# FFN entry: the first three up-projection pairs on the un-normed residual, with rstd applied as their banks are read

## The chip, the cores and the metric

One Trainium2 chip, all 8 cores, one launch. The cores work independently: cores 0 to 6 take 147 rows each of a prompt of 1024, core 7 a sample of 64 rows with a past of 512; each carries two halo rows, so Q = 149 columns. The metric is the device time of the slowest core in microseconds. Line numbers (L1961) are those of the kernel before. In rows, PE is TensorE, PEld its weight loads, DVE VectorE, ACT ScalarE, POOL GpSimd, SPq the queue that issues the DMAs.

## The reference

One layer of a hybrid encoder: adaLN-modulated RMSNorm, three attention groups, an output projection added to the residual through a gate; then a second modulated RMSNorm and a gated MLP with a causal width-3 depthwise convolution; then a final norm. What matters here:

```
x  = x + g1 * (mixed @ w_o)                                   # residual, D = 1024
h  = rmsnorm(x, g_norm2) * (1 + sc2) + sh2                    # second norm
up = h @ w_up ;  a, b = up[:, :2816], up[:, 2816:]            # 22 + 22 tiles of 128 columns
conv = conv_b + w0*a[t-2] + w1*a[t-1] + w2*a[t]
x  = x + g2 * ((silu(conv) * b) @ w_down)
y  = rmsnorm(x, g_final)
```

rmsnorm multiplies each row (token) by one factor rstd = (mean(x^2) + eps)^-1/2. With scale2 = g_norm2 * (1 + sc2), one number per feature, h = (x * scale2) * rstd + sh2, so h @ w = rstd * ((x * scale2) @ w) + sh2 @ w.

## The kernel before

Activations lie feature-major: 128 features on the partitions, 8 feature tiles (k), tokens along the free axis. A product of one output tile is 8 fp32 matmuls (one per k) of a 128x128 weight tile with 149 or 147 columns; each leaves two matmul records in the trace. All weights come as chunks of 512 KB in one order of use through SP's queue (load_chunk, L771) into 19 slots; the FFN's loads start once PV2, the last attention product, is filled.

Every engine runs its own instruction list, written out at build time: TensorE goes through `USES` (from plan_uses: name, PSUM bank, engines that read it), the others through `STAGES` (plan_stages). Semaphore counts follow from these two lists: a product counts s_full; reading a bank counts s_readA (ScalarE) or s_readD (VectorE); a product that starts in a bank waits for the last reader of the bank's user before it (wait_bank_free).

Around the change TensorE's list is: wo0 to wo7 (output projection; six of them need only one last product by then, L1939), N2, then for each group of three tiles ua0 ub0 ua1 ub1 ua2 ub2, ua3 ub3 and so on (L1961), then MC5 (L1699), the down projection (L1580) and FS. The steps that the change touches:

- `wo` d: VectorE adds the gated product to the residual (L1535, reads PSUM), ScalarE squares it (L1198), GpSimd sums the squares of tiles 0 to 6 (L980).
- `N2`: TensorE sums the squares over partitions with two matmuls with ones (L1947 waits for GpSimd's sum, L1949 for the last square).
- `h2`: ScalarE makes rstd from N2 with Ln and Exp (L1015, L1017; rstd is `rb_c`); VectorE multiplies each of 8 tiles by scale2 and rstd (L1541); the shift is added on ScalarE for even k (L1203) and on VectorE for odd k (L1546).
- `ua0`: each of its 8 matmuls waits for its tile of h. Later products wait for weights and banks alone.
- `conv` g: ScalarE copies the three tiles of a from their bank (L1210); GpSimd does halo, taps and bias (L929 to L948).
- `u` g: ScalarE's silu (L1216), then VectorE multiplies it with the three tiles of b out of their bank (L1554).

Of the kernel before, what the change touches and what calls it, by code (L numbers as in the profile page):

```python
# [22 lines left out]
ALU = mybir.AluOpType  # L23
# [3 lines left out]
P = 128  # L27
D = 1024
KT = D // P
LP, LS, PAST = 1024, 64, 512  # L30
CORES, PROMPT_CORES = 8, 7
HALO = 2
# [101 lines left out]
def plan_uses():  # L134
    out = []

    def use(name, bank, readers):
        out.append((name, bank, readers))

    use("XS0", 4, "A")  # L140
    use("XS1", 5, "A")
    for j in range(KT):
        use(f"AR{j}", 7, "A")
        use(f"AC{j}", 7, "A")
    for c in range(2):
        for t in range(4):
            use(f"F{c}{t}", 4 * c + t, "A" if t < 2 else "D")
    use("LN0", 2, "A")
    use("LN1", 4, "A")
    use("T1_0", 1, "A")  # L150
    use("T1_1", 0, "A")
    for t in range(NT):
        use(f"T2_{t}", 2 + t % 2, "AD")
        if t >= 1:
            use(f"ST_{t - 1}", None, "")
        if t + 2 < NT:
            use(f"T1_{t + 2}", 1 - t % 2, "A")
        if t in (1, 4, 7):
            use(f"MC{2 + t // 3}", 5, "D")
    for j in range(3):  # L160
        use(f"zq{j}", 4, "A" if j == 2 else "")
    use("ST_7", None, "")
    use("STA", 6, "D")
    use("STB", 7, "D")
    for j in range(2):
        use(f"rq{j}", 0, "A" if j else "")
    use("SO", 2, "D")
    use("rkT", 6, "A")
    for j in range(2):
        use(f"sq{j}", 3, "A" if j else "")  # L170
    use("zs", 4, "A")
    for j in range(2):
        use(f"rg{j}", 1, "A" if j else "")
    rings = {"lo": (1, 2, 3, 0), "hi": (4, 5, 6, 7)}
    turns = dict.fromkeys(rings, 0)

    def ring_use(ring, name, readers):
        use(name, rings[ring][turns[ring] % len(rings[ring])], readers)
        turns[ring] += 1


    def keys(a, b):
        for n in range(a, b):
            ring_use("lo", f"UK{n}", "AD")

    ring_use("hi", "rot", "D")
    keys(0, 3)
    for t in range(2):
        for a in range(2):
            ring_use("hi", f"att{a}{t}", "D")  # L190
    keys(3, 6)
    ring_use("hi", "O", "A")
    keys(6, 8)
    ring_use("hi", "MEAN", "D")
    ring_use("lo", "UQ0", "AD")
    ring_use("hi", "VAR", "A")
    ring_use("lo", "UQ1", "AD")
    ring_use("lo", "UQ2", "AD")
    ring_use("lo", "KR0", "A")
    ring_use("lo", "KR1", "D")  # L200
    for t in range(NT):
        ring_use("lo", f"UV{t}", "AD"[t % 2])

    for step, banks in (x.split(":") for x in ATTENTION_PRODUCTS.split()):
        banks = [int(b) for b in banks]
        if step[:2] == "MT":
            for half, b in zip("ab", banks):
                use(f"MT{half}{step[2]}", b, "D")
        elif len(banks) == 2:
            for a, b in enumerate(banks):  # L210
                use(f"{step}{a}", b, "A" if step[0] == "S" and int(step[2]) < T_OWN else "D")
        else:
            by_scalar = step[:2] == "SC" and int(step[3]) < T_OWN
            use(step, banks[0], "" if step[:2] == "we" else "A" if by_scalar else "D")
    banks = {int(n[2:]): int(b) for n, b in WE_STEPS}
    banks[WO_EARLY] = (set(range(8)) - {*banks.values(), BANK_PV2}).pop()
    banks[WO_EARLY + 1] = banks[0]
    for d in range(KT):
        use(f"wo{d}", banks[d], "D")
    use("N2", banks[1], "A")  # L220
    for g, fs in enumerate(UP_GROUPS):
        for f in fs:
            use(f"ua{f}", g % 2, "A" if f == fs[-1] else "")
            use(f"ub{f}", 2 + g % 3, "D" if f == fs[-1] else "")
    use("MC5", 0, "D")
    for d, p in DOWN_ORDER:
        use(f"dn{d}.{p}", 5 + d % 3, "D" if p == 2 else "")
    use("FS", 0, "A")
    return out
# [240 lines left out]
def build(nc, I, O):  # L470
    ctx = ExitStack()
    with ctx:
        def sem(name):
            return ctx.enter_context(nc.semaphore(name))

        def sbuf(scope):
            return lambda name, shape, dt=F32: scope.enter_context(nc.sbuf_tensor(name, [P, *shape], dt))
# [27 lines left out]
        ada_scope = ExitStack()  # L505
        ada_raw = sbuf(ada_scope)("ada_raw", [2, 1024])
        ada_scope.close()
        zq_pair = keep("q_latents_and_squares", [2, 3, Q])
        zqs, zsq = zq_pair[:, 0], zq_pair[:, 1]
        sqT = keep("stick_queries", [2, Q])  # L510
# [53 lines left out]
        stick_scope.close()  # L564
        lat_hi = keep("latents_hi", [2, S], F32R)
        ring_b = keep("weights_b", [RING_B, 2, KT, P], F32R)
        tab = keep("query_tables", [N_TAB - TAB_AT["ret_mask"][1]])
        res = keep("residual", [KT, Q])
        second = ExitStack()
# [143 lines left out]
        s_shift = sem("shifted_scores_written")  # L713
        s_p = sem("probs_written")
        s_xn = sem("second_normed_written")
        s_h2n = sem("h2_even_written")
        s_h2odd = sem("h2_odd_written")
        s_conv = sem("conv_summed")
# [6 lines left out]
        def bank(name):  # L725
            return psum[:, BANK_OF[name], :]
# [10 lines left out]
        def wait_read(eng, name, by):  # L737

            eng.wait_ge(s_readA if by == "A" else s_readD, READ_NO[by][name] + 1)
# [128 lines left out]
        def _(pool):  # L868
# [52 lines left out]
            def conv_sums(g):  # L921
# [3 lines left out]
                a = a_ext[:, slot, 0:n]  # L925
                w = v("conv_w", 0, 3 * NF).rearrange("p (j f) -> p j f", j=3)[:, :, fs[0]:fs[0] + n]
                st = v("conv_state", 0, 2 * NF).rearrange("p (j f) -> p f j", j=2)[:, fs[0]:fs[0] + n]
                wait_read(pool, f"ua{fs[-1]}", "A")
                ch.link(pool.tensor_scalar(a[:, :, 0:HALO], a[:, :, 0:HALO], v("halo_kept"), None, ALU.mult))  # L929
                ch.link(pool.tensor_tensor(a[:, :, 0:HALO], a[:, :, 0:HALO], st, ALU.add))  # L930
                for j, at in enumerate((HALO + LS - 2, Q - 2)):
# [61 lines left out]
        def _(act):  # L993
# [46 lines left out]
            for what, i in STAGES:  # L1040
# [158 lines left out]
                elif what == "h2":  # L1199
# [2 lines left out]
                        act.wait_ge(s_xn, k + 1)  # L1202
                        act.activation(hn[:, k], hn[:, k], ACT.Identity, bias=mod[:, 24 + k:25 + k]).then_inc(s_h2n, 1)  # L1203
                    act.preload_act_table_set("silu_and_others")
                elif what == "conv":
                    n, hs = f"ua{UP_GROUPS[i][-1]}", len(UP_GROUPS[i])
                    wait_filled(act, n)
                    if i >= 2:
# [18 lines left out]
        def _(dve):  # L1227
# [55 lines left out]
            for what, i in STAGES:  # L1283
# [247 lines left out]
                elif what == "wo":  # L1531
# [2 lines left out]
                    dve.wait_ge(s_res, 16)  # L1534
                    dve.scalar_tensor_tensor(out=res[:, i], in0=bank(n)[:, 0:Q], scalar=mod[:, 16 + i:17 + i],  # L1535
                                             in1=res[:, i], op0=ALU.mult, op1=ALU.add).then_inc(s_readD, 1)
                elif what == "h2":
                    dve.wait_ge(s_rb, 6)
                    for k in range(KT + 1):
# [8 lines left out]
                elif what == "u":  # L1548
                    fs, slot = UP_GROUPS[i], i % 2
                    hs, n = len(fs), f"ub{fs[-1]}"  # L1550
                    wait_filled(dve, n)
                    dve.wait_ge(s_silu2, i + 1)
                    src = bank(n)[:, 0:hs * Q].rearrange("p (f q) -> p f q", f=hs)[:, :, HALO:Q]
                    dve.tensor_tensor(u[:, fs[0]:fs[0] + hs], src, conv[:, slot, 0:hs], ALU.mult).then_inc(s_readD, 1)  # L1554
                elif what == "down":
# [11 lines left out]
        def _(pe):  # L1567
# [119 lines left out]
            for name, _, _ in USES:  # L1687
# [262 lines left out]
                elif name[:2] in ("ua", "ub"):  # L1950
# [6 lines left out]
                    w = raw_slots[RAW[CH[name]][0]]  # L1957
                    for k in range(KT):
                        if name == "ua0":
                            pe.wait_ge(s_h2odd if k % 2 else s_h2n, k // 2 + 1)  # L1960
                        ins = pe.matmul(out[:, Q * j + at:Q * j + Q], w[:, P * k:P * k + P], hn[:, k, at:],  # L1961
                                        start=(k == 0), stop=(k == KT - 1))
                    ins.then_inc(s_full, 1)
                elif name[:2] == "dn":
# [147 lines left out]
```

## Time and profile before

| | us |
|---|---|
| two runs: median (lowest to highest) | 495.21 (461.37 to 529.06) |
| the profiled execution, device time | 459.93 |
| its span on the slowest core (core 3) | 457.9 |
| spans of all cores | 454.6 to 457.9 |
| TensorE busy in the span | 428.7 |

The profiled execution lies beside the lower of the two runs; its span and the 2.0 us around it are what the rows below add up to. Times in the rows count from the start of the span.

### The profile page before, as it was taken

How to read it: one execution, taken by the hardware profiler on the slowest of the kernel's cores; microseconds unless marked ns; L12 is line 12 of the kernel's file. 1: busy time of each engine (PE TensorE's matmuls, PEld its weight loads, DVE VectorE, ACT ScalarE, POOL GpSimd, SP SyncE). 2: the span in 40 equal slices, each digit the busy share in tenths (PEclk: the TensorE clock that was granted, in tenths of full speed). 3: DMA queues.
4: the chain of work that ended last, by engine and by line, in shares of the span. 5: the costliest groups of instructions: out<-in, count | busy, mean ns of one | idle time of the engine just before them, and what ended most of it. 6: DMA issues, size and time to landing. Idle time of an engine off the chain costs nothing.

```text
span 457.9 us, 7130 instructions; the slowest of 8 cores (454.6 to 457.9 us)
## 1 busy us (share of the span) xinstructions
PE 428.7 (94%) x2884; PEld 379.8 (83%) x2884; DVE 198.9 (43%) x307; ACT 142.4 (31%) x269; POOL 131.0 (29%) x230
## 2 busy tenths in 40 slices
PE   0588999999999999999999999997999999999994
PEld 0136777799989889879877889997999999999994
DVE  2535456985462561475357787463002322100001
ACT  2634445731010021434396954213000000021111
POOL 1200000067475650102221210020455566670001
PEclk9999999999999999999999999998999999999998
DMA  7999693427662549681300000059999999999001
GB/s 196 342 342 303 196 323 116 165 73 217 227 197 73 186 143 325 208 242 57 127 1 1 0 1 2 1 165 311 333 344 340 300 349 345 317 329 346 20 1 53
DMA packets 26991, 87.18 MB, mean 190 GB/s; under 512 B 3152, under 2 KB 4432, under 8 KB 26960
## 3 DMA queue, kind: packets, MB, share of 16 engines
q1 hardware_dynamic: 26960, 86.74, 58.5%
q8 instruction: 23, 0.38, 0.3%
q14 instruction: 8, 0.07, 0.1%
HBM read 85.35 MB, written 1.38 MB: 189 GB/s over the span
## 4 chain that ended last, share of the span: by engine, by line
PE 89%; ACT 3%; DMA 3%; SPq 2%; DVE 1%; issue 1%; DVEq 0%
PE psum L1961 20%; PE psum L1719 15%; PE psum L1580 14%; PE psum L1646 7%; PE psum L1588 5%; PE psum L1883 4%; PE psum L1914 4%; DMA ada_over_h<-in_ada 3%; PE psum L1650 3%; PE psum L1939 3%; PE psum L1623 2%; PE psum L1857 1%; PE psum L1699 1%; PE psum L1810 1%; PE psum L1862 1%; PE psum L1926 1%
## 5 line engine op out<-in xcount | busy, mean ns | idle before, releaser
L1961 PE MATMUL psum<-h,raw_weights_c 128*128 128x147 f32 (+1 forms) x512 | 67.2, 293 | 1.8 <-ACT h L1203 1.8
L1961 PEld LDWEIGHTS psum<-h,raw_weights_c 128*128 128x128 f32 x512 | 66.6, 193 | 2.2 <-issue 2.0
L1719 PE MATMUL psum<-weights_a,h_hi 128*128 128x288 f32 (+1 forms) x256 | 66.4, 348 | 0.0
L1719 PEld LDWEIGHTS psum<-weights_a,h_hi 128*128 128x128 f32 x256 | 44.1, 188 | 5.1 <-issue 0.5
L1719 PE MATMUL psum<-weights_a,h_lo 128*128 128x288 f32 (+1 forms) x128 | 44.0, 344 | 0.0
L1256 DVE SCALAR_TENSOR_TENSOR ada_sums<-ada_raw,silu_c,ada_sums 128x512 f32<-128x512 f32 x42 | 34.3, 858 | 17.8 <-DMA ada_raw<-in_ada 17.6
L880 POOL TENSOR_TENSOR rope_cos_part<-rope_inputs,rope_slots 128x128 f32<-128x128 f32 (+1 forms) x32 | 12.9, 423 | 95.8 <-ACT rope_inputs L1102 75.7
L1646 PE MATMUL psum<-h_hi,weights_a 128*128 128x512 f32 x128 | 37.7, 417 | 2.3 <-ACT h_hi L1072 2.3
L1554 DVE TENSOR_TENSOR u<-psum,conv_sums 128x441 f32<-128x441 f32 (+1 forms) x8 | 4.6, 580 | 69.4 <-ACT conv_sums L1216 69.4
L1580 PE MATMUL psum<-u,raw_weights_c 128*128 128x147 f32 x268 | 34.1, 288 | 0.0
L1580 PEld LDWEIGHTS psum<-u,raw_weights_c 128*128 128x128 f32 x268 | 33.8, 189 | 0.0
L1646 PEld LDWEIGHTS psum<-h_hi,weights_a 128*128 128x128 f32 x128 | 23.7, 196 | 11.9 <-issue 4.2
L1719 PEld LDWEIGHTS psum<-weights_a,h_lo 128*128 128x128 f32 x128 | 24.0, 188 | 2.6
L980 POOL TENSOR_TENSOR residual_squares<-residual_squares 128x149 f32<-128x149 f32 (+1 forms) x12 | 5.5, 462 | 70.9 <-ACT residual_squares L1198 36.7
L1596 PE MATMUL psum<-x_squares,ones 128*128 128x512 f32 x8 | 8.3, 1135 | 15.2 <-DVE x_squares L1281 15.2
L1883 PE MATMUL psum<-mla_queries,mla_keys 128*128 128x149 f32 x128 | 20.8, 299 | 1.0 <-DVE mla_probs L1475 0.8
L1216 ACT ACTIVATE conv_sums<-conv_sums 128x441 f32<-128x441 f32 (+1 forms) x8 | 4.3, 542 | 53.7 <-POOL conv_sums L948 53.7
L1883 PEld LDWEIGHTS psum<-mla_queries,mla_keys 128*128 128x128 f32 x128 | 17.5, 189 | 4.1 <-ACT mla_probs L1185 1.7
L1650 PE MATMUL psum<-h_lo,weights_a 128*128 128x512 f32 x64 | 20.3, 399 | 0.0
L1239 DVE TENSOR_TENSOR weights_a<-raw_weights_a,weights_a 128x1024 fp32r<-128x1024 f32 (+1 forms) x11 | 12.7, 1150 | 16.7 <-ACT weights_a L1010 16.6
L1558 DVE SCALAR_TENSOR_TENSOR residual<-psum,mod,residual 128x147 f32<-128x147 f32 x8 | 3.0, 371 | 37.5 <-PE psum L1580 37.5
L1596 PEld LDWEIGHTS psum<-x_squares,ones 128*128 128x128 f32 x8 | 2.1, 317 | 18.3 <-issue 12.4
(251 smaller groups left out, 804.6 us busy)
## 6 DMA issues: line engine op xcount, KB each, us to landing
raw_weights_c<-in_w SPq DMA_DIRECT2D x47, 512.0 KB, 15.2
raw_weights_a<-in_w SPq DMA_DIRECT2D x26, 512.0 KB, 8.7
ada_raw<-in_ada SPq DMA_DIRECT2D x26, 512.0 KB, 4.1
raw_weights_b<-in_w SPq DMA_DIRECT2D x17, 512.0 KB, 9.9
x_slots<-in_x SPq DMA_DIRECT2D x4, 1024.0 KB, 12.5
ada_over_h<-in_ada SPq DMA_DIRECT2D x8, 512.0 KB, 16.1
ada_late<-in_ada SPq DMA_DIRECT2D x8, 512.0 KB, 12.8
ada_over_weights<-in_ada SPq DMA_DIRECT2D x6, 512.0 KB, 17.4
```

Source lines behind the costliest of these rows:

```text
L880: pool.tensor_tensor(a4[:, :, a], x4[:, :, a], cos.unsqueeze(1).broadcast_to([P, heads, half]), ALU.mult)
L1239: dve.tensor_tensor(lo[:, 0:n], raw_slots[RAW[i][0]][:, 0:n], hi[:, 0:n].bitcast(F32), ALU.subtract)\
L1256: ins = dve.scalar_tensor_tensor(out=total, in0=w, scalar=silu_c[:, k:k + 1], in1=total, op0=ALU.mult, op1=ALU.add)
L1580: ins = pe.matmul(out, raw_slots[RAW[i][0]][:, P * k:P * k + P], moving(k), start=(first and k == 0), stop=(last and k == n - 1))
L1588: ins = pe.matmul(out, w, a, start=(first and k == 0 and j == 0), stop=(last and k == len(pairs) - 1 and j == 2))
L1646: pe.matmul(bank(f"F{c}{t}"), w[:, P * t:P * t + P], h_hi[:, k, cols], start=(k == 0 and j == 0), stop=False)
L1650: ins = pe.matmul(bank(f"F{c}{t}"), hi[:, P * t:P * t + P], h_lo[:, k, cols], start=False, stop=(k == KT - 1))
L1719: ins = pe.matmul(dst, x[:, k, cols], weights(part, k), start=(k == 0 and j == 0), stop=(k == KT - 1 and j == 2))
L1883: ins = pe.matmul(out[:, Q * j:Q * j + Q], kT[:, h, P * t:P * t + P], qT[:, h], start=True, stop=True)
L1914: ins = pe.matmul(out[:, Q * j:Q * j + Q], w, probs[:, g % 2, t, j], start=(t == 0), stop=(t == NT - 1))
L1939: ins = pe.matmul(out[:, 0:Q], w[:, P * k:P * k + P], mix[:, k], start=(fresh and k == 4), stop=(k == 3))
L1961: ins = pe.matmul(out[:, Q * j + at:Q * j + Q], w[:, P * k:P * k + P], hn[:, k, at:], start=(k == 0), stop=(k == KT - 1))
```

## The change

ua0, ub0, ua1, ub1, ua2 and ub2 multiply `h_raw` = residual * scale2, without rstd and shift. h_raw has 150 columns: the last holds the shift sh2 (mod 24 to 31), so column 150 of each product is sh2 @ w. VectorE writes h_raw in stage `wo`, one more instruction behind each residual, and the shift column once. N2 stands behind ua0 and ub0 in TensorE's list and takes bank 5. ua3 is now the product that waits for h. The first a group is read by VectorE: a copy of the three shift sums, a multiply with rstd out of the bank, an add of the sums; GpSimd waits for that. The first b group gets the same three steps ahead of its multiply with silu. h_raw lies over query tables that attention has read by then; b_first and shift_sums lie over buffers of earlier stages. DMAs, their order and their waits stay as they are.

```diff
 plan_uses
-    use("N2", banks[1], "A")
     for g, fs in enumerate(UP_GROUPS):
         for f in fs:
-            use(f"ua{f}", g % 2, "A" if f == fs[-1] else "")
+            use(f"ua{f}", g % 2, ("D" if g == 0 else "A") if f == fs[-1] else "")
             use(f"ub{f}", 2 + g % 3, "D" if f == fs[-1] else "")
+            if f == 0:
+                use("N2", 5, "A")
 GpSimd, conv_sums
-                wait_read(pool, f"ua{fs[-1]}", "A")
+                if g == 0:
+                    pool.wait_ge(s_afirst, 1)
+                else:
+                    wait_read(pool, f"ua{fs[-1]}", "A")
 ScalarE
-                elif what == "conv":
+                elif what == "conv" and i:
 VectorE, stage wo, behind the residual
+                    if i == 0:
+                        wait_filled(dve, "PV2")
+                        dve.tensor_copy(h_raw[:, :, Q:Q + 1], mod[:, 24:32].unsqueeze(2))
+                    wait_read(dve, n, "D")
+                    dve.tensor_scalar(h_raw[:, i, 0:Q], res[:, i], scale2[:, i:i + 1], None, ALU.mult).then_inc(s_hraw, 1)
+                elif what == "conv" and i == 0:
+                    wait_filled(dve, "ua2")
+                    dve.wait_ge(s_rb, 6)
+                    sums = bank("ua2")[:, 0:3 * Q + 3].rearrange("p (f q) -> p f q", f=3)
+                    ch.link(dve.tensor_copy(shift_sums[:, 0].unsqueeze(2), sums[:, :, Q:Q + 1]))
+                    dve.tensor_tensor(a_ext[:, 0], sums[:, :, 0:Q], rb_c[:].unsqueeze(1).broadcast_to([P, 3, Q]), ALU.mult)\
+                        .then_inc(s_readD, 1)
+                    wait_read(dve, "ua2", "D")
+                    dve.tensor_tensor(a_ext[:, 0], a_ext[:, 0], shift_sums[:, 0].unsqueeze(2).broadcast_to([P, 3, Q]), ALU.add)\
+                        .then_inc(s_afirst, 1)
 VectorE, stage u
+                    if i == 0:
...
+                        ch.link(dve.tensor_copy(shift_sums[:, 1].unsqueeze(2), sums[:, :, Q:Q + 1]))
+                        ch.link(dve.tensor_tensor(b_first[:], sums[:, :, HALO:Q], ... rb_c ..., ALU.mult))
+                        ch.link(dve.tensor_tensor(b_first[:], b_first[:], ... shift_sums[:, 1] ..., ALU.add))
+                        dve.tensor_tensor(u[:, 0:3], b_first[:], conv[:, slot, 0:hs], ALU.mult).then_inc(s_readD, 1)
+                        continue
 TensorE
                         if name == "ua0":
+                            pe.wait_ge(s_hraw, k + 1)
+                        if name == "ua3":
                             pe.wait_ge(s_h2odd if k % 2 else s_h2n, k // 2 + 1)
-                        ins = pe.matmul(out[:, Q * j + at:Q * j + Q], w[:, P * k:P * k + P], hn[:, k, at:],
+                        x, width = (h_raw, Q + 1) if f < 3 else (hn, Q)
+                        ins = pe.matmul(out[:, width * j + at:width * j + width], w[:, P * k:P * k + P], x[:, k, at:],
```

## Rows read from the trace of the kernel before

**Rows 1.** The page, busy time and 40 slices (PEclk: granted TensorE clock in tenths).
```profile
PE 428.7 (94%) x2884; PEld 379.8 (83%) x2884; DVE 198.9 (43%) x307; ACT 142.4 (31%) x269; POOL 131.0 (29%) x230
...
PEclk9999999999999999999999999998999999999998
```

**Rows 2.** Chain of work that ended last: start, us, engine, what, line, instructions.
```profile
314.83 90.19 PE psum L1961 x698
...
406.70 44.39 PE psum L1580 x352
```

**Rows 3.** Timeline, TensorE, N2 to ua0: start, duration, instructions, [idle before <- releaser].
```profile
310.52 0.41 PE L1947 MATMUL psum<-residual_squares,ones 128*128 128x149 f32 x2
311.51 0.52 PE L1949 MATMUL psum<-residual_squares,ones 128*128 128x149 f32 x2 [0.57 <-ACT residual_squares L1198]
313.83 6.34 PE L1961 MATMUL psum<-h,raw_weights_c 128*128 128x149 f32 x33 [1.80 <-ACT h L1203]
...
314.83 15.24 PEld L1961 LDWEIGHTS psum<-h,raw_weights_c 128*128 128x128 f32 x107 [0.23 <-DVE h L1546]
```

**Rows 4.** Stretches, core 3: length, busy PE PEld DVE ACT POOL, granted clock, DMA.
```profile
39.00:42.00 3.00, 1.72 (x17) 1.05 (x10) 2.42 (x4) 1.92 (x4) 0.00 (x0) 1.00 0.91 232
...
310.50:319.90 9.40, 7.03 (x39) 6.39 (x38) 3.66 (x13) 4.02 (x8) 0.00 (x0) 0.82 1.00 318
319.90:405.00 85.10, 85.10 (x677) 85.10 (x675) 15.58 (x22) 7.55 (x14) 49.32 (x69) 1.00 1.00 332
```

**Rows 5.** The same view, core 0, around the same place.
```profile
308.00:322.00 14.00, 11.64 (x76) 11.02 (x75) 3.90 (x14) 4.34 (x9) 0.76 (x2) 0.88 1.00 320
```

**Rows 6.** Instructions of L1961: ns min/median/max, first and last start.
```profile
L1961 PE MATMUL psum<-h,raw_weights_c x482: 286/288/293, 319.6 to 404.7; 128*128 128x147 f32 x81, 128*128 128x149 f32 x80
```

**Rows 7.** The same view, VectorE lines L1535 and L1546.
```profile
L1535 DVE SCALAR_TENSOR_TENSOR residual<-psum,mod,residual x8: 360/364/374, 305.4 to 310.7; 128x149 f32<-128x149 f32 x8
...
L1546 DVE TENSOR_SCALAR h<-h,mod x4: 292/297/298, 313.7 to 315.9; 128x149 f32<-128x149 f32 x4
```

**Rows 8.** Timeline, VectorE and GpSimd, ahead of and in the output projection.
```profile
302.01 1.09 DVE L1525 RECIPROCAL gate_sigmoid_and_q_rstd<-psum 64x149 f32<-64x149 f32 x1
303.13 0.32 DVE L1527 TENSOR_TENSOR mixed<-psum,gate_sigmoid_and_q_rstd 64x149 f32<-64x149 f32 x1
305.38 1.77 DVE L1535 SCALAR_TENSOR_TENSOR residual<-psum,mod,residual 128x149 f32<-128x149 f32 x6 [1.93 <-PE psum L1939]
...
306.48 2.65 POOL L980 TENSOR_TENSOR residual_squares<-residual_squares 128x149 f32<-128x149 f32 x5 [36.25 <-ACT residual_squares L1198]
```

**Rows 9.** Instructions of L1564 (VectorE) and of L980 and L990 (GpSimd).
```profile
L1564 DVE TENSOR_TENSOR y<-y,residual_rstd x2: 621/896/1172, 453.2 to 453.8; 128x441 f32<-128x441 f32 x2
...
L980 POOL TENSOR_TENSOR residual_squares<-residual_squares x12: 440/448/502, 306.5 to 446.5; 128x149 f32<-128x149 f32 x6, 128x147 f32<-128x147 f32 x6
...
L990 POOL TENSOR_TENSOR y<-y,residual_rstd x1: 1187/1187/1187, 453.3 to 453.3; 128x294 f32<-128x294 f32 x1
```

**Rows 10.** SP's issues of the chunks of ua0 and of ub0, and their landing.
```profile
L771 SPq DMA_DIRECT2D raw_weights_c<-in_w x1: 429/429/429, 301.4 to 301.4; - x1
...
DMA to landing us min/median/max: 7.3/7.3/7.3
...
L771 SPq DMA_DIRECT2D raw_weights_c<-in_w x1: 1327/1327/1327, 301.9 to 301.9; - x1
...
DMA to landing us min/median/max: 9.4/9.4/9.4
```

**Rows 11.** Timeline, ScalarE and VectorE, from N2 to the last tile of h.
```profile
312.07 0.39 ACT L1015 ACTIVATE residual_rstd<-psum,eps 128x149 f32<-128x149 f32 x1 [0.61 <-PE psum L1949]
...
315.87 0.30 DVE L1546 TENSOR_SCALAR h<-h,mod 128x149 f32<-128x149 f32 x1
```

**Rows 12.** Instructions of L1210 and L1554, the reads of the a and b banks.
```profile
L1210 ACT ACTIVATE ffn_a<-psum x8: 295/545/546, 326.2 to 403.1; 128x447 f32<-128x447 f32 x7, 128x149 f32<-128x149 f32 x1
...
L1554 DVE TENSOR_TENSOR u<-psum,conv_sums x8: 312/618/619, 334.4 to 410.7; 128x441 f32<-128x441 f32 x7, 128x147 f32<-128x147 f32 x1
```

More of the change, by code:

```diff
@@ L507, in build @@
         ada_scope.close()
+        first_scope = ExitStack()
+        b_first, shift_sums = sbuf(first_scope)("b_first", [3, OWN]), sbuf(first_scope)("shift_sums", [2, 3])
+        first_scope.close()
         zq_pair = keep("q_latents_and_squares", [2, 3, Q])
@@ L566, in build @@
         ring_b = keep("weights_b", [RING_B, 2, KT, P], F32R)
+        raw_scope = ExitStack()
+        h_raw = sbuf(raw_scope)("h2_unnormed", [KT, Q + 1])
+        raw_scope.close()
         tab = keep("query_tables", [N_TAB - TAB_AT["ret_mask"][1]])
@@ L715, in build @@
         s_xn = sem("second_normed_written")
+        s_hraw = sem("second_unnormed_written")
+        s_afirst = sem("first_a_written")
         s_h2n = sem("h2_even_written")
@@ L1552, in _ @@
                     dve.wait_ge(s_silu2, i + 1)
+                    if i == 0:
+                        sums = bank(n)[:, 0:3 * Q + 3].rearrange("p (f q) -> p f q", f=3)
+                        ch.link(dve.tensor_copy(shift_sums[:, 1].unsqueeze(2), sums[:, :, Q:Q + 1]))
+                        ch.link(dve.tensor_tensor(b_first[:], sums[:, :, HALO:Q],
+                                                  rb_c[:, HALO:Q].unsqueeze(1).broadcast_to([P, 3, OWN]), ALU.mult))
+                        ch.link(dve.tensor_tensor(b_first[:], b_first[:],
+                                                  shift_sums[:, 1].unsqueeze(2).broadcast_to([P, 3, OWN]), ALU.add))
+                        dve.tensor_tensor(u[:, 0:3], b_first[:], conv[:, slot, 0:hs], ALU.mult).then_inc(s_readD, 1)
+                        continue
                     src = bank(n)[:, 0:hs * Q].rearrange("p (f q) -> p f q", f=hs)[:, :, HALO:Q]
```

## The prediction

> **What bounds the kernel now.** I read the page first: TensorE is busy for 428.7 us, 94% of the span, and the other engines for less than half of it [rows 1]. So only time in which TensorE stands still, or runs slowly, is to be had. The row of the granted clock has two slices below 9 [rows 1]: the last, where TensorE's work is over, and the 28th (309 to 320 us), where the output projection ends and the up-projection begins. The chain of waits has TensorE in one piece from 314.83 us over all up-projections (90.19 us), and the down projection as another piece of 44.39 us [rows 2]. The stretch from 319.9 to 405 has TensorE busy for all of its 85.10 us at clock 1.00, 677 records [rows 4]: 0.126 us from record to record, 2.01 us for a chunk of 16. Nothing but TensorE's own rate bounds that stretch, so what is saved ahead of it arrives at the end, as long as weights and banks keep up.
>
> Then I looked at the place in TensorE's timeline. The first sum of squares starts at 310.52, the second waits 0.57 us for the last square, ua0 waits 1.80 us for h, and a weight load inside ua0 waits 0.23 us for the next tile [rows 3]. Together 2.60 us stand still. Behind it the clock falls: over 310.5 to 319.9 the mean grant is 0.82, where the next stretch has 1.00 [rows 4], that is some 3.4 us at 1.2 GHz instead of 2.4 GHz. I asked for one window over the same place on every core: all eight read 0.88 over 308 to 322, as core 0 does [rows 5], and (1 - 0.88) x 14 = 1.7 us agrees with (1 - 0.82) x 9.4 = 1.7 us. So the wait costs twice: standing still, then running slowly.
>
> **The change part by part.**
>
> *The gap on TensorE (gain).* Afterwards ua0 and ub0 stand where the gap was, and N2 runs between ub0 and ua1 with its squares long written. (a) Idle time: 0.57 + 1.80 + 0.23 = 2.60 us [rows 3]. (b) Clock: 1.7 us [rows 4], if no stop brings it down. (c) At each of the three stops TensorE also loses the tail of a matmul, which takes 0.288 us [rows 6] where the next follows after 0.126 us: 3 x 0.162 = 0.49 us. Sum 4.8 us. Check against the stretch itself: it is 9.40 us long and holds 36 records (4 of N2, 32 of ua0 and ub0), which at 0.126 take 4.54 us; 4.86 us are lost there.
>
> *The 150th column (loss).* 6 products of 16 records, one column more each, at 0.126 us / 149 = 0.85 ns: 0.08 us. Forms of 147 and 149 columns share one range of 286 to 293 ns [rows 6], so no jump is in sight. Net gain 4.7 us.
>
> *The 8 multiplies that write h_raw (hidden).* VectorE gets, behind each residual (0.364 us), a multiply like L1546 (0.297 us) [rows 7] that waits for it. The price of that wait: a reciprocal of 1.09 us from 302.01 ends at 303.10, and the multiply that needs it starts at 303.13 [rows 8], so 0.03 us. A pair takes 0.69 us, and the next residual queues behind it. (The new wait for PV2 is one that VectorE has already passed.) Before, six residuals came from 305.38 in 1.77 us [rows 8]; now six pairs and the shift column (a copy of 8 numbers, under 0.3 us by the 149 numbers of L1546, and above nothing; I take 0.16) last to 305.38 + 0.16 + 4.14 = 309.7. The seventh pair ends at 310.4. The last residual cannot start before 310.7 [rows 7], so the last tile of h_raw is there at 311.4. TensorE needs it with ua0's 15th record, 310.52 + 14 x 0.126 = 312.3. The cover is 0.9 us; past that, ua0 stands still at its last tile. ScalarE's squares and GpSimd's sum of them come up to 1.5 us later than before, but N2 is now asked for at 310.52 + 4.1 = 314.6, some 3 us later.
>
> *GpSimd beside those multiplies.* GpSimd adds squares at the same time, five of them within 2.65 us [rows 8], 0.448 us each [rows 9]. That the two engines can hold each other up the trace shows at the end: of VectorE's two equal multiplies of y one takes 0.621 and the other 1.172 us, while GpSimd's own of 1.187 us runs from 453.3 [rows 9]. Bounds for the change: nothing held, 311.4 as above; or each of six adds holds a multiply for all of its length, 6 x 0.448 = 2.7 us, and h_raw ends at 305.38 + 0.16 + 8 x 0.69 + 2.7 = 313.8, which stops ua0 for 1.5 us. An add starts some 0.45 us behind the end of its residual (the first at 306.48 [rows 8], its residual done near 306.0) and so meets only the last 0.2 us in front of the next multiply: six times that is 1.0 to 1.2 us, against a cover of 0.9. I take 0 to 0.3 us and count it as nothing. The Trainium skill, "SBUF — State Buffer", section "Who interferes with whom", speaks against this part of the change: a multiply by a per-partition number from SBUF to SBUF may use the port pair that GpSimd owns too, and whichever starts second stands until the first is done. The trace agrees for y (1.172 against 0.621 us); taken at its worst the rule makes the sum 1.5 us smaller.
>
> *N2, rstd and h, moved.* N2's two matmuls are moved behind two products on TensorE; no other queue is passed, SP's list is untouched. From the first read of N2 at 312.07 to the end of the last tile of h at 316.17 took 4.1 us [rows 11]. Now N2 ends at 310.52 + 36 x 0.126 + 0.2 = 315.3, h is whole at 319.4, and ua3 asks for it after 100 records, at 310.52 + 12.7 = 323.2. Cover 3.8 us, paid for by ua1 to ub2.
>
> *Reads of the first banks (hidden).* ua2 is full at 310.52 + 84 x 0.126 + 0.2 = 321.3. VectorE, free since 319.4, copies three columns (under 0.3 us), multiplies (0.62, as L1554 [rows 12]) and adds (0.62 to 1.17, as y [rows 9]): GpSimd can start at 322.7 to 323.4. Before, ScalarE's copy from 326.2 took 0.545 us [rows 12], so GpSimd started at 326.7 at the earliest: it gains with TensorE. The first u (at 334.4 before [rows 12]) becomes four instructions, 1.9 to 2.7 us instead of 0.62, and starts some 3 us sooner. Behind these waits on VectorE stand only the later reads; on TensorE ua6 wants bank 0 back at 310.52 + 196 x 0.126 = 335.2, 12 us after it is read, and ub9 bank 2 some 14 us later still. VectorE is busy for 15.58 of 85.10 us there [rows 4]. Price nothing.
>
> *Weights.* ua0's chunk was issued at 301.4 and landed 7.3 us later, at 308.7; ub0's at 301.9 + 9.4 = 311.3 [rows 10]. They are now asked for at 310.5 and 312.5: covers 1.8 and 1.2 us. Loads start with PV2, which does not move. If that cover is gone, TensorE waits for SP's chunk.
>
> **Sum.** 2.60 + 1.7 + 0.49 - 0.08 = 4.7 us on every core alike (rows 5 read the same on all), so 459.93 - 4.7 = 455.2 us. The base is the profiled execution; the median 495.21 is of two runs, 461.37 and 529.06, and the forecast is for an execution like the profiled one and the lower of these.
>
> **The rivals.**
>
> *A small stop remains.* The last tile of h_raw comes late because GpSimd holds the multiplies, or ub0's chunk lands a microsecond later than here. For it: covers of 0.9 and 1.2 us are thin, and y shows the hold. Against it: the adds meet the multiplies only in part, and DMA order is unchanged. In 39 to 42 us TensorE stood still for 3.00 - 1.72 = 1.28 us and the clock stayed at 1.00 [rows 4], so such a stop costs its own length: up to 1.5 us, 455.5 to 456.7.
>
> *The clock falls all the same.* If such stops, or the dense start after attention, still bring TensorE to 1.2 GHz for a while, term (b) is lost: 456.9, and 458.4 with the stop above. For it: before, single stops of 0.57 and 1.80 us were enough. Against it: those were two in a row with little between, and in all slices of the attention before, dense or not, the grant is full [rows 1].
>
> *The projection becomes VectorE's (slower than before).* Place: the eight pairs. If both halves of a pair are held as y's multiply was, by 0.55 us each, a pair takes 1.79 us, h_raw ends at 305.5 + 14.3 = 319.9, and ua1 starts 22 records later, with the clock down again 1.7 us more, at 324.4 instead of 319.9: 459.93 + 4.5 = 464. It decides from a pair of 1.45 us on (h_raw at 317.1), or 1.24 us with the clock down. Against it: GpSimd has only six adds, 2.7 us in all.
>
> *No gain at all* would need ua0 to wait for h as before; but its only other waits are bank 0, read with wo1 before 307, and its chunk.
>
> **How the numbers follow.** Forecast as summed 0.66; small stop 0.16; clock 0.12; VectorE-bound 0.03; the rest 0.03. A change under 2% (9.2 us) is about what a measurement of this kernel can tell from none. All cases but the VectorE-bound end lie at 0.3 to 1.0% faster, and even that one is under 1% slower; to pass 9.2 us either way something not in these rows must happen. Faster 0.03, within 0.94, slower 0.03. The range: by the stretch's own loss (4.86 - 0.08) the time is 455.1, and less the 0.3% (1.4 us) that 459.93 and 461.37 lie apart it is 453.7; upward the clock and the stop together give 458.4, and half that scatter 459.1.
>
> **What would show it.** In the profile after: N2's rows between ub0 and ua1 with no idle beside them; PEclk at 1.00 through 310 to 320; h_raw's last multiply ending before 312.3, pairs of 0.7 to 0.9 us; ua3 without a wait; the first GpSimd tap some 3 us earlier; no wait for a chunk. Wrong would be a stop at ua0's last matmuls, a second stretch at 1.2 GHz, or ua3 waiting for h.

## The result and the profile after

The changed kernel took 455.97 us, the median of 12 runs (454.72 to 477.42), against 464.12 us of 10 runs of the kernel before (459.52 to 529.06). The medians hold runs in which one die ran at a lower clock; the ratio of the undisturbed runs is 0.9893 [0.9872, 0.9915], 1.07% or some 4.9 us faster. The profiled execution took 456.41 us with a span of 454.6, where before had 459.93 and 457.9.

The page of the kernel after, busy time and granted clock (as [rows 1]):

```profile
PE 427.7 (94%) x2884; PEld 379.2 (83%) x2884; DVE 205.7 (45%) x322; ACT 141.9 (31%) x268; POOL 128.2 (28%) x230
...
PEclk9999999999999999999999999999999999999999
```

VectorE has 15 instructions and 6.8 us more, as listed in the prediction, and ScalarE one less; the 28th slice of the clock is full. The timeline of the kernel after on core 3, from the end of the projection to the first tap of GpSimd (columns as in [rows 3]; all engines in order of time):

```profile
306.62 0.38 DVE L1547 SCALAR_TENSOR_TENSOR residual<-psum,mod,residual 128x149 f32<-128x149 f32 x1 [1.93 <-PE psum L1975]
306.91 0.17 DVE L1551 COPY h_unnormed<-mod 128x8 f32<-128x8 f32 x1
...
307.04 0.30 DVE L1553 TENSOR_SCALAR h_unnormed<-residual,scale 128x149 f32<-128x149 f32 x1
...
307.69 4.24 PE L1975 MATMUL psum<-mixed,raw_weights_c 128*128 128x149 f32 x32
...
309.38 0.50 POOL L992 TENSOR_TENSOR residual_squares<-residual_squares 128x149 f32<-128x149 f32 x1 [0.20 <-ACT residual_squares L1210]
...
309.59 0.38 DVE L1553 TENSOR_SCALAR h_unnormed<-residual,scale 128x149 f32<-128x149 f32 x1
309.89 0.36 DVE L1547 SCALAR_TENSOR_TENSOR residual<-psum,mod,residual 128x149 f32<-128x149 f32 x1
...
311.77 4.22 PE L2000 MATMUL psum<-h_unnormed,raw_weights_c 128*128 128x150 f32 x32
311.97 0.37 DVE L1547 SCALAR_TENSOR_TENSOR residual<-psum,mod,residual 128x149 f32<-128x149 f32 x1 [0.67 <-PE psum L1975]
...
312.38 0.30 DVE L1553 TENSOR_SCALAR h_unnormed<-residual,scale 128x149 f32<-128x149 f32 x1
...
315.83 0.42 PE L1983 MATMUL psum<-residual_squares,ones 128*128 128x149 f32 x2
...
316.08 0.42 PE L1985 MATMUL psum<-residual_squares,ones 128*128 128x149 f32 x2
...
316.33 8.28 PE L2000 MATMUL psum<-h_unnormed,raw_weights_c 128*128 128x150 f32 x64
316.53 0.39 ACT L1027 ACTIVATE residual_rstd<-psum,eps 128x149 f32<-128x149 f32 x1 [3.83 <-PE psum L1985]
...
320.34 0.30 DVE L1573 TENSOR_SCALAR h<-h,mod 128x149 f32<-128x149 f32 x1
...
322.64 0.16 DVE L1558 COPY shift_sums<-psum 128x3 f32<-128x3 f32 x1 [2.00 <-PE psum L2000]
322.83 0.62 DVE L1559 TENSOR_TENSOR ffn_a<-psum,residual_rstd 128x447 f32<-128x447 f32 x1
323.49 0.62 DVE L1562 TENSOR_TENSOR ffn_a<-ffn_a,shift_sums 128x447 f32<-128x447 f32 x1
324.22 0.32 POOL L941 TENSOR_SCALAR ffn_a<-ffn_a,vectors 128x6 f32<-128x6 f32 x1 [12.34 <-DVE ffn_a L1562]
...
324.45 5.73 PE L2000 MATMUL psum<-h,raw_weights_c 128*128 128x149 f32 x44
```

No TensorE row carries an idle time: ua0 (311.77) follows the projection, N2 (315.83) follows ub0, ua1 (316.33) follows N2, ua3 (324.45) follows ub2. The last multiply ends at 312.68. TensorE wants it at 311.77 + 14 x 0.126 = 313.53, so the cover is 0.85 us; h is whole at 320.64, 3.8 us before ua3. The stretches on core 3 (columns as in [rows 4]):

```profile
310.50:319.90 9.40, 9.40 (x77) 9.40 (x76) 4.02 (x15) 2.80 (x9) 0.96 (x3) 1.00 0.97 316
...
319.90:400.00 80.10, 80.10 (x636) 80.10 (x635) 21.07 (x31) 8.65 (x15) 43.98 (x68) 1.00 1.00 332
```

The place that held 39 records at clock 0.82 [rows 4] holds 77 at 1.00. The same view over 308 to 322 reads 14.00 us busy at 1.00 on each of the eight cores, where it read 0.88 before [rows 5].

For what follows I measure one stretch on every core, from the start of the projection's last record (0.126 us ahead of the next row's) to the end of TensorE's last record. A stop below is time in which TensorE stands idle between two records, a fall is time at half the clock (1.2 GHz, granted clock 0.50). On core 3 the stretch was 452.42 - 310.40 = 142.02 us before and is 137.25 after: 4.77 us. Over the cores it was 141.56 to 142.02 and is 137.25 to 137.31: 4.3 to 4.8 us. The span of core 3 fell by 3.3 only, because of something ahead of the changed place, the same view of core 3 in the kernel after:

```profile
166.00:174.00 8.00, 7.78 (x50) 7.59 (x50) 3.39 (x6) 2.40 (x4) 1.41 (x6) 0.79 0.81 227
```

Before, this window reads 8.00 us busy at clock 1.00, with 64 records for these 50. Of the eight cores after, 2 and 3 have this fall, and they are the slowest two; the projection of core 3 so ends 1.25 us later than before.

### The profile page after: what moved, and what is told of

Read it like the earlier page. It is cut to its first block, busy times and chain, and to the rows that moved or that the text cites. A ratio compares the mean times of both kernels' runs of the same rounds, so it can differ in the third digit from the quotient of the medians.

```text
span 454.6 us, 7145 instructions; the slowest of 8 cores (450.2 to 454.6 us)
## 1 busy us (share of the span) xinstructions
PE 427.7 (94%) x2884; PEld 379.2 (83%) x2884; DVE 205.7 (45%) x322; ACT 141.9 (31%) x268; POOL 128.2 (28%) x230
## 4 chain that ended last, share of the span: by engine, by line
PE 82%; DMA 8%; DVE 3%; ACT 3%; SPq 2%; issue 1%; DVEq 0%
PE psum L2000 20%; PE psum L1616 14%; PE psum L1755 11%; PE psum L1682 6%; PE psum L1919 4%; PE psum L1950 4%; PE psum L1624 3%; DMA ada_over_h<-in_ada 3%; DMA ada_raw<-in_ada 3%; PE psum L1686 3%; PE psum L1975 3%; DMA retention_masks<-in_tab 2%; PE psum L1659 2%; PE psum L1735 2%; PE psum L1893 1%; DVE ada_sums L1268 1%
## 5 line engine op out<-in xcount | busy, mean ns | idle before, releaser
L2000 PE MATMUL psum<-h,raw_weights_c 128*128 128x149 f32 (+1 forms) x416 | 53.1, 288 | 0.0
L2000 PEld LDWEIGHTS psum<-h,raw_weights_c 128*128 128x128 f32 x416 | 52.8, 189 | 0.0
L889 POOL TENSOR_TENSOR rope_cos_part<-rope_inputs,rope_slots 128x128 f32<-128x128 f32 (+1 forms) x32 | 13.9, 456 | 93.4 <-ACT rope_inputs L1114 74.3
L1268 DVE SCALAR_TENSOR_TENSOR ada_sums_late<-ada_late,silu_c,ada_sums_late 128x512 f32<-128x512 f32 x14 | 13.4, 1014 | 24.4 <-DMA ada_late<-in_ada 24.4
```

Source lines behind the costliest of these rows:

```text
L889: pool.tensor_tensor(a4[:, :, a], x4[:, :, a], cos.unsqueeze(1).broadcast_to([P, heads, half]), ALU.mult)
L1268: ins = dve.scalar_tensor_tensor(out=total, in0=w, scalar=silu_c[:, k:k + 1], in1=total, op0=ALU.mult, op1=ALU.add)
L2000: ins = pe.matmul(out[:, width * j + at:width * j + width], w[:, P * k:P * k + P], x[:, k, at:], start=(k == 0), stop=(k == KT - 1))
```

## Experiments

Each ratio is to the kernel before on the same chip. The runs below fell on four chips. On three of them the up-projection ran at a granted clock of 0.81 for most or part of the time (last section), and the kernels take 477 to 488 us; what is compared was run side by side. Where a ratio, which goes by the slowest core, is too coarse, I add the mean span of the eight cores over the executions behind the ratio.

### What can a measurement tell?

**null** is the kernel before, **again** the kernel after, both unedited.

> The kernel before, timed against itself. The prediction took 2% (9.2 us) for what a measurement of this kernel can tell from no change. If that holds, the interval here is some 1% wide to each side or wider. Rival: runs agree much better than that, the interval is within 0.3% to each side around 1.000, and a change of 1% is plain to see. The profile should show the clock fall behind N2 again, the granted clock near 0.88 over 14 us around it.

> The changed kernel once more, unaltered, beside the others of this call. Expected 0.989 of before (0.987 to 0.992), no idle of TensorE between the output projection and ua3, clock 1.00 there. A second theory, that the gain depends on how the weights happen to land, would show a stop at ua0 or ub0 and a smaller gain, 0.992 to 0.995.

Measured, on the first chip: null 486.08 us against 486.16, ratio 0.9994 [0.9981, 1.0007]; again 482.75 us, 0.9905 [0.9873, 0.9938]. All the intervals of this document are 0.13 to 0.33% wide to each side, not 2%: a change of 1% shows plainly, one of 0.2 to 0.3% does not always, as fill_before_3 shows below. At 0.81 TensorE still has no stop in the kernel after, and the ratio agrees with that of the first comparison (0.9893). The clock fell behind N2 in only five of null's eight cores, not in all as before; its stretch is 166.0 to 166.2 us on those without the fall and 167.0 to 169.1 on those with it, against 163.5 to 164.7 of again. (The upper ends are of cores with one more fall at some 420 us, two in null and three in again; the last section comes back to it.)

### The clock fall alone

**fill_before**, run on three chips (with _2 and _3), is the kernel before with matmuls of no use in the idle time, so that TensorE still waits for h but does not stand still. They write a bank that nobody reads then.

```diff
 TensorE, N2
                     pe.matmul(out[:, 0:n], ones, sq_c[:, 0, 0:n], start=True, stop=False).then_inc(s_sums, 1)
+                    for _ in range(2 if name == "N2" else 0):
+                        pe.matmul(psum[:, 4, 0:Q], ones, mix[:, 0], start=True, stop=True)
                     pe.wait_ge(s_sqres, KT * round_no)
                     pe.matmul(out[:, 0:n], ones, sq_c[:, KT - 1, 0:n], start=False, stop=True).then_inc(s_sums, 1)
+                    for _ in range(7 if name == "N2" else 0):
+                        pe.matmul(psum[:, 4, 0:Q], ones, mix[:, 0], start=True, stop=True)
```

> The kernel before, with 2 matmuls into a free bank between N2's two and 7 behind them (0.25 us each), where TensorE stood still: nothing is computed with them. h comes no sooner. If the clock fall is worth its 1.7 us and comes from the standing still, TensorE stays at 1.00 behind N2 and the kernel is 1.7 us faster than before (0.9963). If the clock falls whatever TensorE does there (rival), the time stays at 1.000. If all the gain of the change were idle time, also 1.000.

> Again the kernel before with nine idle matmuls around N2, since in the call before both dies were granted 0.81 from 306 us on, which hides a term of 1.7 us. Measured per core from the end of the output projection to TensorE's last record (141.6 to 142.0 us before, 137.25 us in the changed kernel, at clock 1.00): expected 140.2 us and no fall of the clock on any core if the clock is worth 1.3 to 1.7 us of the gain; 141.8 us with a fall if the clock falls whatever TensorE does there (rival). As a whole: 0.9965 of before, or 1.000.

> Again the kernel before with nine idle matmuls around N2. At clock 1.00: no fall behind N2 on any core and 140.2 to 140.5 us from the end of the output projection to the last record (141.6 to 142.0 before), 0.9965 as a whole, if the clock's fall was worth 1.3 to 1.7 us; 141.8 us and a fall if it comes whatever TensorE does there (rival). Where the grant is 0.81 for most of the FFN, as in the two calls before, the time stays within 0.1%: 0.999.

Measured: 0.9989 [0.9974, 1.0005] and 0.9992 [0.9967, 1.0016] on the two chips with 0.81, and 0.9997 [0.9971, 1.0022] (461.43 us against 461.68) on the one with clock 1.00. As a ratio the last is a miss: no gain is shown by it. The mean span of the eight cores does show one: 457.50 us before and 456.67 in fill_before_3, 0.8 us less (11 and 8 executions, which scatter by 0.3 to 0.4 us). On the other two chips it is 0.7 and 0.5 us less; null, on the first of them, has 0.1. The trace is sharper still. fill_before_3 on core 3, TensorE's timeline:

```profile
309.78 0.41 PE L1947 MATMUL psum<-residual_squares,ones 128*128 128x149 f32 x2
310.03 0.67 PE L1949 MATMUL psum<-mixed,ones 128*128 128x149 f32 x4
310.76 0.52 PE L1951 MATMUL psum<-residual_squares,ones 128*128 128x149 f32 x2
311.12 1.94 PE L1953 MATMUL psum<-mixed,ones 128*128 128x149 f32 x14
313.08 13.14 PE L1965 MATMUL psum<-h,raw_weights_c 128*128 128x149 f32 x97
```

and the timeline of its weight loads behind N2:

```profile
313.05 0.81 PEld L1965 LDWEIGHTS psum<-h,raw_weights_c 128*128 128x128 f32 x6 [0.22 <-issue]
314.08 0.55 PEld L1965 LDWEIGHTS psum<-h,raw_weights_c 128*128 128x128 f32 x4 [0.22 <-DVE h L1546]
314.86 5.21 PEld L1965 LDWEIGHTS psum<-h,raw_weights_c 128*128 128x128 f32 x40 [0.23 <-DVE h L1546]
```

and its window over the place:

```profile
308.00:322.00 14.00, 13.91 (x103) 12.98 (x102) 3.96 (x14) 4.34 (x9) 0.83 (x2) 1.00 0.97 310
```

The clock stays at 1.00, on all eight cores. ua0 starts 3.30 us behind N2's first record, as before (313.83 - 310.52 = 3.31 [rows 3]), so the filling did not delay it. The stretch is 140.73 us on this core, where before has 142.02: the fall alone is worth 1.29 us (0.83 on core 2, the least), not 1.7. Inside ua0 there are now two waits for a tile of h where before had one [rows 3]: a TensorE at full clock catches up with VectorE. What is left to the change, 140.73 - 137.25 = 3.48 us, is the wait for h.

### One stop, elsewhere

**n2_late** (and n2_late_2, on another chip) is the kernel after with N2 behind ub2 instead of ub0, so that ua3 has to wait for h: one stop, with nothing ahead of it. **n2_late_fill** puts seven useless matmuls behind that N2.

```diff
 plan_uses
-            if f == 0:
+            if f == 2:
                 use("N2", 5, "A")
 TensorE, N2, n2_late_fill alone
                     pe.matmul(out[:, 0:n], ones, sq_c[:, KT - 1, 0:n], start=False, stop=True).then_inc(s_sums, 1)
+                    for _ in range(7 if name == "N2" else 0):
+                        pe.matmul(psum[:, 4, 0:Q], ones, mix[:, 0], start=True, stop=True)
```

> The changed kernel with N2 behind ub2 instead of ub0, so that ua3 waits for h with nothing to cover it. One stop of 1.8 us and one of 0.23 us come back, the 0.57 us for the last square do not. If a single stop leaves the clock at 1.00: 2.0 + 2 x 0.16 = 2.3 us slower than the changed kernel, 0.994 of before. If the clock falls as it did before: 4.0 us slower, 0.9976. If the wait for h was not what cost time (rival): 0.989.

> Again the changed kernel with N2 behind ub2, so that ua3 waits for h uncovered, hoped for at clock 1.00 on all cores (two cores had it in the first run: 139.93 us without and 141.48 with a fall of the clock, from the end of the output projection to the last record, against 137.25). Expected: one stop of 1.79 us on every core, and either value on each core, so a single stop can but need not bring the clock down; as a whole 0.995 to 0.998 of before. If the fall needs the two stops of the kernel before (rival): 139.9 us on all eight cores.

> N2 behind ub2 as in n2_late, with 7 matmuls into a free bank behind it, computing nothing, so that TensorE hardly stands still while it waits for h. n2_late showed one stop of 1.79 us, a stretch of 139.93 us without a fall of the clock (core 5) and 141.48 with one (core 4). Expected: no fall on any core, 139.7 to 139.9 us, so the wait alone costs 2.5 us and the fall of the clock, where it came, another 1.55. If the fall has nothing to do with standing still (rival), cores still differ by 1.5 us.

Measured: the stop is 1.79 us on every core of both. n2_late has no ratio, as its cores ran at different clocks, but two of them show the stop at full clock: core 4 and then core 5, TensorE's timeline at ua3, both granted 1.00 until there.

```profile
322.36 12.56 PE L2000 MATMUL psum<-h,raw_weights_c 128*128 128x149 f32 x80 [1.79 <-ACT h L1215]
```

```profile
324.12 11.00 PE L2000 MATMUL psum<-h,raw_weights_c 128*128 128x149 f32 x80 [1.80 <-ACT h L1215]
```

The same stop, and the same 80 records: 12.56 us on core 4, where the clock fell behind the stop, 11.00 on core 5, where it did not. Of the six cores at 0.81 two fell; in n2_late_2, all at 0.81, four of eight. n2_late_2 took 485.45 us, 0.9984 [0.9963, 1.0005]; n2_late_fill 480.14, 0.9996 [0.9972, 1.0019], with no fall near ua3 on any core. So a single stop of 1.8 us can bring the clock down and need not, and by these ratios moving N2 so far gives nearly the whole gain back. The 0.9984 lies a little above the 0.995 to 0.998 expected. The mean span of the eight cores keeps 0.5 us of the gain in n2_late_2 and 1.7 us in n2_late_fill. The 139.7 to 139.9 us expected of n2_late_fill could not be seen, as its clock went between 0.81 and 1.00.

### A half-size stop

**n2_first** (and n2_first_2) is the kernel after with N2 straight behind the projection, as before, but with ua0 to ub2 still on h_raw. TensorE then waits for the last square alone.

```diff
 plan_uses
+    use("N2", 5, "A")
     for g, fs in enumerate(UP_GROUPS):
...
-            if f == 0:
-                use("N2", 5, "A")
```

> The changed kernel with N2 straight behind the output projection, as before, and ua0 behind it; all else as changed. TensorE then waits 0.57 us for the last square (plus 0.16 us tail) and for nothing else: 138.0 us from the end of the output projection to the last record against 137.25. As a whole 0.7 us slower than the changed kernel, 0.991 of before. If a single stop of 0.6 us brings the clock down (rival): 139.5 us, 0.994.

> Again the changed kernel with N2 straight behind the output projection. At clock 1.00: one stop of 0.57 us for the last square, 138.0 us against 137.25 and no fall of the clock, as a whole 0.991 of before. If VectorE's multiplies of h_raw delay the last square as well, a little more, 138.1. If a stop as short as that brings the clock down on some core (rival): 139.5 us there.

Measured: 477.78 us, 0.9949 [0.9927, 0.9971], and 483.37 us, 0.9924 [0.9897, 0.9952]. n2_first_2 on core 0, at clock 0.81, TensorE's timeline:

```profile
309.76 0.48 PE L1982 MATMUL psum<-residual_squares,ones 128*128 128x149 f32 x2
310.76 0.59 PE L1984 MATMUL psum<-residual_squares,ones 128*128 128x149 f32 x2 [0.52 <-ACT residual_squares L1209]
311.18 14.85 PE L1999 MATMUL psum<-h_unnormed,raw_weights_c 128*128 128x150 f32 x96
```

One stop, of 0.29 to 0.52 us on the eight cores, and no fall behind it on any. On core 0 ua3 starts 16.12 us behind the projection where again has 15.31: 0.81 us for a stop of 0.52. Lost beside it are the tail of the matmul ahead of it and 0.11 us behind it: the two records after the stop take 0.59 us, the two before it 0.48. Both halves of the change count, then: most of the gain comes without moving N2 behind ub0, the rest with it. The intervals of n2_first_2 and again overlap, so that this order rests on the traces. The 0.9949 of n2_first, short of the 0.991 expected, stands on a chip where the clock came and went and the kernel after was not run; what that kernel would read there is not known.

### The cover of the last tile of h_raw

**double_raw** (and double_raw_2) is the kernel after with each multiply done twice, the first time into a tile of h that is written over later. If the cover is 0.9 us, eight more multiplies must use it up.

```diff
 VectorE, stage wo
                     wait_read(dve, n, "D")
+                    ch.link(dve.tensor_scalar(hn[:, i], res[:, i], scale2[:, i:i + 1], None, ALU.mult))
                     dve.tensor_scalar(h_raw[:, i, 0:Q], res[:, i], scale2[:, i:i + 1], None, ALU.mult).then_inc(s_hraw, 1)
```

> The changed kernel with each multiply of h_raw done twice, the first into h2, where nobody reads it. A pair on VectorE grows from 0.64 to 0.69 us by 0.33 us to about 1.0, the last tile comes at 306.6 + 0.16 + 8 x 1.0 = 314.8 on a core whose projection ends at 311.8, and ua0 wants it at 313.5: a stop of 1.0 to 1.3 us at ua0's last tiles. If the cover of 0.9 us is right: 138.2 to 138.8 us from the end of the output projection to the last record, with the clock at 1.00 (0.991 to 0.992 of before). If the clock falls for that stop: 139.9 to 140.3 us (0.995). If VectorE was never near TensorE (rival): 137.25 us, 0.989.

> Again the changed kernel with each multiply of h_raw done twice (the first copy is read by nobody): in the call before the clock stood at 0.81 and TensorE was slower than VectorE. There a pair took 0.95 us and the last tile came 0.3 us before it was wanted. At clock 1.00 the eight pairs end at 5.2 + 8 x 0.95 = 7.7 us behind the first residual's start, ua0 wants the last tile 6.9 us behind it: a stop of 0.8 to 1.0 us, 138.1 to 138.3 us from the end of the output projection to TensorE's last record against 137.25, if the cover of 0.9 us in the prediction is of the right size and the clock stays. With a fall of the clock up to 139.8. If VectorE has far more cover than that (rival): no stop, 137.25 us. At 0.81 again: no stop.

Measured: at 0.81 (double_raw: 478.44 us, 0.9952 [0.9933, 0.9971]) no stop at all: the slower TensorE asks later. Its ratio is the one expected for a fall of the clock, yet there is none near ua0; as for n2_first on the same chip, the kernel after was not run there, and why the gain is smaller stays open. At clock 1.00 (double_raw_2: 457.62 us, 0.9914 [0.9885, 0.9943]) one stop, TensorE on core 3:

```profile
309.50 2.18 PE L2001 MATMUL psum<-h_unnormed,raw_weights_c 128*128 128x150 f32 x14
312.10 2.54 PE L2001 MATMUL psum<-h_unnormed,raw_weights_c 128*128 128x150 f32 x18 [0.42 <-DVE h_unnormed L1554]
```

and VectorE on the same core, the last tile but one and the last:

```profile
310.80 0.30 DVE L1554 TENSOR_SCALAR h_unnormed<-residual,scale 128x149 f32<-128x149 f32 x1
311.01 0.37 DVE L1547 SCALAR_TENSOR_TENSOR residual<-psum,mod,residual 128x149 f32<-128x149 f32 x1
311.42 0.30 DVE L1553 TENSOR_SCALAR h<-residual,scale 128x149 f32<-128x149 f32 x1
311.75 0.30 DVE L1554 TENSOR_SCALAR h_unnormed<-residual,scale 128x149 f32<-128x149 f32 x1
```

TensorE would reach the 15th record of ua0 at 309.50 + 14 x 0.126 = 311.26, and the tile is there at 312.05. With a VectorE that has no pause left, the tiles come 0.95 us apart, and the stretch is 138.18 us, 0.93 more than after. The clock is at 1.00 over 308 to 322. Of the 0.93 us, some 0.7 are the stop: 0.42 idle, 0.16 of tail, and 0.10 because the second record behind the stop starts 0.23 us after the first, where 0.126 is usual. The other 0.2 are lost at the tile before, 0.12 us late, for which the timeline shows no idle time. The projection can be pushed to VectorE's pace, as the slower rival had it, but only a little way.

## Why the prediction was right and wrong

**The bound on what can be told failed, and the chances with it.** The prediction took 2% (9.2 us) as what a measurement of this kernel can tell from no change, and so put 0.94 on no change for a gain that it summed to 4.7 us. null reads 0.9994 with 0.13% either way, 0.6 us. The comparison's interval, 0.9872 to 0.9915, is well clear of 1: a gain of 1% can be told, and by its own sum the prediction should have said faster. Two runs of 461.37 and 529.06 say nothing of what a comparison can tell; nor did any row support the 2%, and for its range the prediction itself took a scatter of 0.3% (1.4 us), less than a third of its gain.

**The time held**: 455.2 forecast, 455.97 measured, 456.41 in the profiled execution, whose slowest two cores carry a clock fall at 169 us that no term had.

**The sum, 4.7 us, held on core 3 (4.77), but its terms cannot be taken one by one.** By the rows of before, N2 and the wait cost 3.31 us up to ua0, less 0.50 for N2's four records: 2.80. ua0 to ub2 took from there to 17.45 us behind the projection's end, 14.14 us for 96 records that need 12.10: 2.04 lost, of which the slow clock is 1.7 and waits for tiles 0.34. Together 3.14 for terms (a) and (c), where the prediction had 3.09, which is in part luck. The 0.23 us in (a) are idle time of the weight loads; TensorE's row of ua0 has none [rows 3], and its records lie 0.29 us apart there instead of 0.126, so that 0.16 is lost and not 0.23 + 0.16. The two real stops cost more than idle time and tail: L1949's two records take 0.52 us behind a stop, L1947's 0.41 [rows 3]. The two errors nearly cancel.

fill_before_3 takes the clock fall out alone: the 96 records take 16.16 - 3.30 = 12.86 us, so 0.76 is now lost to the tiles of h. The slow clock had hidden 0.4 us of waits. By itself term (b) is worth 1.3 us on this core, not 1.7, and the wait for h 3.48; only where both go does the sum come out. On core 2 the fall began 0.3 us before ua0, in the idle time, and is worth 0.83 us.

**The hidden parts stayed hidden, with the margins forecast.** Last tile of h_raw 0.85 us early (forecast 0.9), h 3.8 us before ua3 (3.8), no wait of TensorE for a chunk. GpSimd's first tap comes 12.45 us behind the projection's end, in the range forecast (12.2 to 12.9), where before it came 3.8 us later. The pairs take 0.62 to 0.69 us.

**GpSimd hardly holds VectorE.** The eight multiplies of h_raw take 0.30, 0.30, 0.33, 0.37, 0.38, 0.37, 0.33 and 0.30 us, 0.30 us more in all than eight of 0.297 [rows 7], the upper end of the 0 to 0.3 that the prediction took; two adds take 0.50 instead of 0.448 [rows 9]. It costs nothing, as the last residual starts only when TensorE has closed its product. The add from 309.38 to 309.88 and the multiply from 309.59 to 309.97, shown above, run side by side. The rule of the Trainium skill weighed in the prediction ("SBUF — State Buffer", "Who interferes with whom"), that the second of two stands until the first is done, would at its worst have had this multiply end at 310.18: here the trace does not agree, while it did for y [rows 9]. Whether this multiply uses the port pair of that rule, no row shows.

**The rivals.** A small stop remains: not so, and double_raw_2 shows its price where it is forced (0.93 us, no fall). The clock falls all the same: not so; behind attention TensorE is dense on all eight cores and the grant full. The projection becomes VectorE's: it would take a pair of 1.45 us; pairs of 0.95 us cost 0.93. No gain: not so.

## What to carry to other kernels

A per-token factor commutes with the product, so a matmul need not wait for a norm's reduction: let the first few products run on the un-normed input, apply the factor when their banks are read, and put the reduction behind enough of them to cover its chain (here two products, 4.1 us, ahead of the reduction, and four more, 8.1 us, over the 4.8 us from N2 until h is whole). Price a stop on a dense engine as one whole, the wait, the tail and the slow clock behind it, since taking away one of them exposes part of another. And measure what a comparison can tell, with a copy of the kernel, before a small gain is called none.

## What was not expected

**A second clock level.** null on core 0 of the first chip, 270 to 300 us and 320 to 400 us (columns as in [rows 4]):

```profile
270.00:300.00 30.00, 30.00 (x252) 28.37 (x251) 17.87 (x22) 9.23 (x11) 0.00 (x0) 1.00 0.01 1
320.00:400.00 80.00, 80.00 (x529) 80.00 (x528) 13.14 (x21) 6.12 (x11) 32.81 (x51) 0.81 0.99 326
```

TensorE is busy throughout both, at 1.00 in the attention, which moves 1 GB/s, and at 0.81 in the up-projection, which moves 326; 529 records stand where the kernel after has 636 in 80.10 us at 1.00. It held from some 306 to 467 us. On another chip it came and went (on four cores 15 us and more at 0.81, 4 us and more at 1.00), and on the one of fill_before_3 the window of 320 to 400 us reads 1.00 with 332 GB/s (core 2). The Trainium skill, "TensorE: Matmul & The Clock Gate", section "Seeing it yourself", says that dense matmuls on three cores of a die bring the whole die to 13/16. The level is the one seen here (13/16 is 0.8125), the rest is not: from 270 to 300 us all eight cores of null are busy without a pause at 1.00, and on the chip of fill_before_3 the clock stays at 1.00 to the end of the up-projection. Nor does a whole die change together: in n2_late, on the chip of null, cores 4 and 5 stay at 1.00 while 6 and 7 of the same die are at 0.81 over 330 to 400 us, and the weights come at much the same rate to both (329 GB/s on core 4, 333 on core 6). What sets the level off, no run here tells.

**A stop is no sure fall.** The pair of 0.57 and 1.80 us brought the clock down on all eight cores in the profile of before, and on five of eight in null; a single 1.79 on one of two cores at 1.00 and on six of fourteen at 0.81; single stops of 0.42 and 0.52 in double_raw_2 and n2_first_2 on none. What decides between cores with equal stops stays open.

**A fall needs no stop.** In again, cores 2, 3 and 6 fall at some 420 us. Core 2, TensorE's timeline and the window of the fall:

```profile
417.76 2.21 PE L1735 MATMUL psum<-ones,ada_sums_late 128*128 128x1 f32 x16
419.84 2.56 PE L1616 MATMUL psum<-u,raw_weights_c 128*128 128x147 f32 x9
```

```profile
419.80:423.20 3.40, 3.40 (x16) 3.40 (x16) 0.48 (x2) 1.19 (x2) 1.92 (x5) 0.50 0.39 137
```

TensorE has no idle time here. What stands ahead of the fall is 2 us of matmuls with a single column each (MC5). Such matmuls, there behind a wait of 0.22 to 0.35 us, also stand ahead of the fall at 169 us on cores 3 and 2 of the kernel after; its other six cores run them there without a wait and without a fall. The other five cores of again run them without a fall, too. So neither the busy row nor the stops alone tell where the clock falls. The matmuls that kept it up in fill_before_3 have 149 columns; whether narrow ones would have done it, no run tells.
